# Sample states and memory attention of a gated-delta layer: units taken in pairs, state products over two row groups, gate scaling moved

## What was changed

The 64-partition halves of a chunk's memory attention are now issued together: `pair_scores`, `pair_out` and `pair_keep` take both units of a chunk, alternating the halves from matmul to matmul (`pair_scores` on rows 0-63 and 64-127, `pair_out` on columns 0-63 and 64-127), and the copy of the result is one of 128 partitions instead of two of 64. In `second`, keys `KdS` and errors `e` are held twice, on partitions 0-31 and 32-63; GpSimd masks 64x512 elements instead of 32x1024, and the 8 products alternate between the two row groups and two PSUM banks. ScalarE writes the errors twice, GpSimd makes `KdS` twice. The scaling of the last two gate chunks and the masks of head 1 move from the delta block into this one. The order of work on TensorE, ScalarE and VectorE is written out by hand.

```diff
-        def unit_scores(pe, u):
-            c, j = divmod(u, 2)
-            k = slice(64 * j, 64 * j + 64)
-            if u >= 2:
-                pe.wait_ge(m_x, u - 1)
+        def pair_scores(pe, c):
+            wait_after(pe, m_x, 2 * c)
             for a in range(2):
-                ins = TE.matmul(pp[j][:, 512 + a * MEM:512 + (a + 1) * MEM], qmT[k, a, c * P:(c + 1) * P], mem_kT[k, 0, a, :], start=True, stop=True)
+                for j in range(2):
+                    k = slice(64 * j, 64 * j + 64)
+                    ins = TE.matmul(pp[j][:, 512 + a * MEM:512 + (a + 1) * MEM], qmT[k, a, c * P:(c + 1) * P], mem_kT[k, 0, a, :], start=True, stop=True)
             ins.then_inc(m_s, 1)
...
-        def unit_out(pe, u):
-            pe.wait_ge(m_e, u + 1)
-            wait_after(pe, m_k, u)
-            j = u % 2
+        def pair_out(pe, c):
+            pe.wait_ge(m_e, 2 * c + 2)
+            wait_after(pe, m_k, c)
             for a in range(2):
                 for m in range(2):
-                    at = a * P + 64 * j
-                    ins = TE.matmul(pp[3][64 * j:64 * j + 64, 512 + a * P:512 + (a + 1) * P], mem_v[:, 0, m, at:at + 64], m_prT[:, 2 * a + m, :],
-                                    start=(m == 0), stop=(m == 1))
+                    for j in range(2):
+                        at = a * P + 64 * j
+                        pT = m_prT[j].rearrange("p (k t) -> p k t", t=P)
+                        ins = TE.matmul(pp[3][64 * j:64 * j + 64, 512 + a * P:512 + (a + 1) * P], mem_v[:, 0, m, at:at + 64], pT[:, 2 * a + m, :],
+                                        start=(m == 0), stop=(m == 1))
             ins.then_inc(m_o, 1)
...
-        def unit_keep(dve, u):
-            c, j = divmod(u, 2)
-            k = slice(64 * j, 64 * j + 64)
-            dve.wait_ge(m_o, u + 1)
-            V.tensor_copy(uT[k, 6:8, c * P:(c + 1) * P], pp[3][k, 512:512 + 2 * P].rearrange("p (a t) -> p a t", a=2)).then_inc(m_k, 1)
+        def pair_keep(dve, c):
+            dve.wait_ge(m_o, c + 1)
+            V.tensor_copy(uT[:, 6:8, c * P:(c + 1) * P], pp[3][:, 512:512 + 2 * P].rearrange("p (a t) -> p a t", a=2)).then_inc(m_k, 1)
...
-        KdS = head_tiles(ring[0], 4096)[0][0:NS]
-        e = KbS
+        KdS = head_tiles(ring[0], 4096)[0][0:2 * NS]
+        e = head_tiles(x_flat, 3072)[0][0:2 * NS]
...
-        km = [toks[0:NS, 1, 2 * k:2 * k + 2, :].rearrange("t c n -> t (c n)")[:, 0:DB * P].rearrange("t (b n) -> t b n", b=DB)
-              for k in range(2)]
+        km = [toks[0:2 * NS, 1, k, 0:DB // 2 * P].rearrange("t (b n) -> t b n", b=DB // 2) for k in range(2)]
+
+        def scale_gate(c):
+            zv = zs[:ROWS[c], c, :].rearrange("p (h d) -> p h d", d=P)
+            G.tensor_tensor(zv, zv, bc(g_on[:ROWS[c], :], 1, DN_H), ALU.mult)
...
-            G.tensor_tensor(km[k], bc(KdS[:, h, :], 1, DB), bc(const("col_of")[0:NS, :], 2, P), ALU.mult).then_inc(s_km, 1)
+            G.tensor_tensor(km[k], bc(KdS[:, h, :], 1, DB // 2), bc(const("col_of_halves")[0:2 * NS, :], 2, P), ALU.mult).then_inc(s_km, 1)
...
-                        for dst, src, f in (((KbS, 1, beG), (VbS, 2, beta)), (), ((KdS, 1, ekd),))[c - 1]:
+                        for dst, src, f in (((KbS, 1, beG), (VbS, 2, beta)), (), ((KdS[0:NS], 1, ekd), (KdS[NS:2 * NS], 1, ekd)))[c - 1]:
+                            if c == NC_P - 1:
+                                for g in range(2):
+                                    pool.wait_ge(d_D[g], NC_P)
+                                pool.wait_ge(s_g, kept_samples)
                             G.tensor_tensor(dst, tok[src][0:NS, NC_P, :].rearrange("p (h d) -> p h d", h=DN_H), bc(f[0:NS, NC_P, :], 2, P),
                                             ALU.mult).then_inc(s_g, 1)
-                    if c == NC_P - 1:
-                        pool.wait_ge(s_g, 3)
-                        pool.wait_ge(s_w, 1)
-                        sample_masks(0)
-                        sample_masks(1)
-                    else:
+                            kept_samples += 1
+                    if c < NC_P - 1:
                         scale_gate(c)
-                scale_gate(NC_P - 1)
-                scale_gate(NC_P)
+                pool.wait_ge(s_g, 4)
+                pool.wait_ge(s_w, 1)
+                sample_masks(0)
...
-                    TE.matmul(pp[3][o:o + NS, 0:P], sGT[:, h, :], e[:, h, :], start=True, stop=True)
-                    for b in range(DB):
-                        ins = TE.matmul(pp[b // 4][:, (b % 4) * P:(b % 4 + 1) * P], km[h % 2][:, b, :], e[:, h, :], start=True, stop=True)
+                    TE.matmul(pp[3][o:o + NS, 0:P], sGT[:, h, :], e[0:NS, h, :], start=True, stop=True)
+                    for b in range(DB // 2):
+                        for n in range(2):
+                            k = slice(NS * n, NS * n + NS)
+                            ins = TE.matmul(pp[n][:, b * P:(b + 1) * P], km[h % 2][k, b, :], e[k, h, :], start=True, stop=True)
                     ins.then_inc(s_second, 1)
 
-                unit_scores(pe, 0)
-                unit_scores(pe, 1)
+                pair_scores(pe, 0)
                 first(0)
+                first(1)
                 unit_turn(pe, 0)
-                unit_out(pe, 0)
-                unit_scores(pe, 2)
-                for h in range(DN_H):
-                    if h + 1 < DN_H:
-                        first(h + 1)
-                    unit_turn(pe, h + 1)
-                    second(h)
-                    unit_out(pe, h + 1)
-                    if h + 3 < UNITS:
-                        unit_scores(pe, h + 3)
-                unit_turn(pe, UNITS - 1)
-                unit_out(pe, UNITS - 1)
+                second(0)
+                unit_turn(pe, 1)
+                pair_scores(pe, 1)
+                first(2)
+                pair_out(pe, 0)
+                second(1)
+                unit_turn(pe, 2)
+                first(3)
+                unit_turn(pe, 3)
+                second(2)
+                pair_scores(pe, 2)
+                pair_out(pe, 1)
+                first(4)
+                unit_turn(pe, 4)
+                second(3)
+                unit_turn(pe, 5)
+                pair_scores(pe, 3)
+                first(5)
+                pair_out(pe, 2)
+                second(4)
+                unit_turn(pe, 6)
+                second(5)
+                unit_turn(pe, 7)
+                pair_out(pe, 3)
             def _(pool):
+                sample_masks(1)
                 for h in range(2, DN_H):
                     sample_masks(h)
+                    if h < 4:
+                        scale_gate(NC_P - 3 + h)
...
+                def keep_errors(h):
+                    act.wait_ge(s_first, h + 1)
+                    o = 2 * NS * (h % 2) + NS
+                    for n in range(2):
+                        ins = S.activation(e[NS * n:NS * n + NS, h, :], pp[2][o:o + NS, 0:P], ACT.Copy)
+                    ins.then_inc(s_e, 1)
...
+                def read(h):
                     o = 2 * NS * (h % 2)
                     dve.wait_ge(s_first, h + 1)
+                    V.tensor_scalar(rows_o[0:NS, NC_P, h * P:(h + 1) * P], pp[2][o:o + NS, 0:P], eG[0:NS, NC_P, h:h + 1], None, ALU.mult).then_inc(s_row, 1)
                     V.tensor_tensor(sS[h % SB], sS[h % SB], bc(dS[:, :, h], 2, P), ALU.mult).then_inc(s_dec, 1)
+
+                def update(h):
+                    o = 2 * NS * (h % 2)
                     orow = rows_o[0:NS, NC_P, h * P:(h + 1) * P]
-                    V.tensor_scalar(orow, pp[2][o:o + NS, 0:P], eG[0:NS, NC_P, h:h + 1], None, ALU.mult).then_inc(s_row, 1)
-                    unit_norm(dve, d_unit, h + 2)
                     dve.wait_ge(s_second, h + 1)
-                    dve.wait_ge(s_row, 2 * h + 1)
-                    V.tensor_tensor(orow, orow, pp[3][o:o + NS, 0:P], ALU.add).then_inc(s_row, 1)
                     dve.wait_ge(s_dec, h + 1)
                     for n in range(2):
                         w = sS[h % SB][:, 4 * n:4 * n + 4, :]
                         ins = V.tensor_tensor(w, w, pp[n][:, 0:512].rearrange("p (b v) -> p b v", b=4), ALU.add)
                     ins.then_inc(s_upd, 1)
-                    unit_keep(dve, h + 1)
-                    if h + 3 < UNITS:
-                        unit_max(dve, d_unit, h + 3)
-                unit_keep(dve, UNITS - 1)
+                    dve.wait_ge(s_row, 2 * h + 1)
+                    V.tensor_tensor(orow, orow, pp[3][o:o + NS, 0:P], ALU.add).then_inc(s_row, 1)
+
+                pair_max(dve, d_unit, 0)
+                unit_norm(dve, d_unit, 0)
+                read(0)
+                unit_norm(dve, d_unit, 1)
+                update(0)
+                pair_max(dve, d_unit, 1)
+                read(1)
+                unit_norm(dve, d_unit, 2)
+                pair_keep(dve, 0)
+                update(1)
+                unit_norm(dve, d_unit, 3)
+                read(2)
+                update(2)
```

(74 more changed lines are left out.)

## The program it belongs to

```
# samples: B = 8, 4 tokens, per head
e = u_i - w_i @ S                        # errors; u, w from the triangular solve
o = q_i @ S + qk_i @ e                   # output rows
S = S * d_i + k_i.T @ e                  # state update, per sample: (128 x 4) @ (4 x 128)
# prompt memory attention
s = einsum('blhd,bmhd->bhlm', q, mk) * MEM_HD ** -0.5
p = softmax(s, axis=-1)
mo = einsum('bhlm,bmhd->blhd', p, mv)
# later, the gate
o = rms_norm(o, g_onorm) * silu(z)
```

## The kernel as it stood

| what | before |
|---|---|
| median of 3 runs | 1611.39 us (1607.28 to 1642.58) |
| the profiled execution: its own time / its span | 1609.77 us / 1608.0 us |
| mean granted TensorE clock | 0.931 |
| PE / DVE / ACT / POOL busy, share of the span | 86% / 37% / 22% / 14% |
| L2132, experts: matmuls on 64-column halves, 256 columns, 1728 of them | 224.9 us busy, mean of one 402 ns |
| L1813: matmuls on all 128 columns, 512 columns, 256 of them | 114.9 us busy, mean of one 613 ns |

### Profiler output for the unedited kernel

How to read it: one execution, slowest core, us unless ns; L and a number is a source line. 1 busy time by engine, 2 the same in 40 slices (tenths; PEclk the granted TensorE clock), 3 DMA queues, 4 the chain that set the end, 5 groups by cost and what they waited for, 6 DMA issues and landing times. The chain is left out here.

```text
span 1608.0 us, 22031 instructions
## 1 busy us (share of the span) xinstructions
PE 1378.0 (86%) x8615; PEld 909.2 (57%) x8615; DVE 591.6 (37%) x1412; ACT 354.4 (22%) x943; POOL 222.2 (14%) x223
## 2 busy tenths in 40 slices
PE   6999999898879689978759999999878869998880
PEld 3688876686644555544426675666554355554440
DVE  3355537544621422311126444554341141231115
ACT  2144234242230111110112022234231101111102
POOL 0000000144200022222221001001000012222213
PEclk9999999798969879999988999999889969999996
DMA  9893021413345579999964104016155079999985
GB/s 314 250 211 121 34 85 21 112 41 128 111 166 211 215 267 381 381 391 402 398 235 158 38 1 197 1 66 228 39 205 235 2 302 337 381 396 402 403 320 189
DMA packets 119601, 336.77 MB, mean 209 GB/s; under 512 B 28885, under 2 KB 69437, under 8 KB 94623
## 3 DMA queue, kind: packets, MB, share of 16 engines
q1 hardware_dynamic: 103218, 283.29, 48.7%
q0 software_dynamic: 15040, 47.74, 8.3%
q10 hardware_dynamic: 1248, 4.46, 0.7%
HBM read 305.00 MB, written 46.17 MB: 218 GB/s over the span
## 5 line engine op out<-in xcount | busy, mean ns | idle before, releaser
L2132 PE MATMUL pp<-ring,uT 128*64 128x256 f32 x1728 | 224.9, 402 | 40.0 <-issue 32.6
L2132 PEld LDWEIGHTS pp<-ring,uT 128*64 128x64 f32 x1728 | 122.2, 138 | 134.1 <-issue 66.5
L555 PE MATMUL pp<-uT,ring 128*128 128x272 f32 x576 | 135.2, 393 | 0.9 <-PEq L359 0.9
L555 PEld LDWEIGHTS pp<-uT,ring 128*128 128x128 f32 x576 | 108.2, 190 | 22.0 <-issue 1.0
L1813 PE MATMUL pp<-ring,uT 128*128 128x512 f32 x256 | 114.9, 613 | 4.3 <-PEq L135 4.3
L2171 DVE COPY uT<-pp 128x128 f32<-128x128 f32 x64 | 18.7, 292 | 237.6 <-PE pp L2142 237.6
L2153 PE MATMUL pp<-ring,uT 128*64 128x512 f32 x432 | 101.8, 592 | 1.2 <-ACT uT L2183 1.2
L2177 ACT ACTIVATE uT<-pp 128x128 f32<-128x128 f32 x64 | 17.7, 277 | 368.4 <-PE pp L2132 368.4
L2307 POOL DMA_INDIRECT expert_rows<-uT,row_of_slot x64 | 64.7, 1011 | 239.1 <-ACT uT L2183 239.1
L1813 PEld LDWEIGHTS pp<-ring,uT 128*128 128x128 f32 x256 | 50.2, 197 | 67.8 <-issue 67.8
L2302 POOL DMA_INDIRECT consts<-normed_rows,token_of_slot x64 | 61.0, 954 | 177.6 <-PE pp L2120 145.7
(11 more groups left out here) (613 smaller groups left out, 2210.2 us busy)
## 6 DMA issues: line engine op xcount, KB each, us to landing
ring<-in_w_exp_gate SPq DMA_DIRECT2D x54, 1024.0 KB, 21.7
ring<-in_w_exp_up SPq DMA_DIRECT2D x54, 1024.0 KB, 28.2
ring<-in_w_exp_down SPq DMA_DIRECT2D x54, 1024.0 KB, 28.5
expert_rows<-consts SPq DMA_DIRECT2D x1, 12544.0 KB, 64.1
ring<-in_w_in_a SPq DMA_DIRECT2D x4, 3072.0 KB, 14.9
scaled_rows<-in_w_exp_gate SPq DMA_DIRECT2D x10, 1024.0 KB
scaled_rows<-in_w_exp_up SPq DMA_DIRECT2D x10, 1024.0 KB
scaled_rows<-in_w_exp_down SPq DMA_DIRECT2D x10, 512.0 KB, 23.9
```

The lines of the kernel that those rows point to most:

```text
L555: TE.matmul(pp[n % 2][:, at], w[:, j, ct * P:(ct + 1) * P], uT[:, j, t], start=(j == 0), stop=(j == DJ - 1))
L2132: ins = TE.matmul(pp[0][q * SLOTS:(q + 1) * SLOTS, b * 512:b * 512 + 2 * P], xT[b][:, j, :], w[:, :, j, q, :], start=(j == 0), stop=(j == ...
```

## Timing with the edit

Change in run time: -1.1%.

| | before | after |
|---|---|---|
| median | 1626.69 us (4 runs, 1607.28 to 1642.58) | 1591.30 us (4 runs, 1589.42 to 1593.44) |
| ratio | | 0.9888, 95% interval 0.9855 to 0.9921 |
| profiled execution, time / span | 1609.77 / 1608.0 us | 1593.44 / 1591.6 us |
| mean granted clock | 0.931 | 0.930 |
| first mask of head 0 to next block | 67.24 us | 51.74 us |

The ratio leaves out two runs of before at 1642 us that were disturbed and rests on its two others, so it, and not the difference of the medians, is the size of the effect: 1.1%, 13 to 23 us, some 18. The profiled spans differ by 16.4 us.

What follows compares the result with a forecast made beforehand. The prediction took TensorE as the limit where the change acts, busy 42.07 of 48 us. From 1611.4 us it took 5 for the hand-over and 10 for the block, giving 1596 us, range 1587 to 1607.

Steps and rivals of the forecast that it cites:

- Each halves: 14 us less of TensorE.: Rewritten block: with halves overlapping two by two, key products, scores and outputs (12.3, 8.9, 8.7 us) fall to 6 + 4 + 4.
- Not all arrives; the block is 10 us shorter.: Rewritten block: of 14 us off TensorE, waits between chained engines leave the 57 us block 10 us shorter.
- TensorE's busy time in the block from 50 to 36 us: Rewritten block: taking 14 us off TensorE's 50 leaves 36, beside 35 on VectorE.
- queues wait for each other as forecast: Rewritten block: with in-order queues and maximum, exponential, normalising and transposing chained between engines, each turn will show waits.
- The engines can pass 5 us earlier, and the moved work should be hidden.: Hand-over from delta block: moving gates and head 1's masks saves 5 us; that work then runs hidden beside TensorE.
- the 2 us that the forecast took off VectorE for copies: Rewritten block: VectorE's 37 us of work falls by only about 2 for copies, to 35.
- the sum: Whole kernel: 1611.4 us less 5 at the hand-over and 10 in the block gives 1596.
- The store's tail stays.: End of the block: the last state's store must land before the block ends and still follows near the end, so its tail remains.

## Looking back

### Where the prediction held, and the step of it that failed

The measured time is 1591.3 us against a forecast of 1596 and a range of 1587 to 1607; the ratio, 0.9888 (0.9855 to 0.9921), says some 18 us where 15 were forecast. In the traces the stage took 15.5 us less, 5.0 at the hand-over and 10.5 in the block, against 5 and 10. That these two agree so well is partly luck, as their parts show below.

**Main cause.** TensorE's work in this block was its limit, and the change made it 12.4 us shorter (busy 51.87 to 39.49 us) by running matmuls of two row groups or two column halves side by side; besides, the engines no longer wait 5 us for GpSimd before the block. The first is shown for the products: with only these spread over two row groups in the old kernel, a head's products went from 2.05 to 1.16 us, the block from 56.9 to 52.0, and the kernel's ratio to before was 0.9929. So the 15.5 us come in three steps, each a difference between two traces: 6.7 for the products over two row groups (5.0 in the block, 1.7 by masks of half the size ahead of it), 3.3 more for units in pairs with the new order of the queues (1.2 of them because the last store landed sooner), and 5.5 more for the moved gate scaling and masks (3.3 at the hand-over, 2.2 in a block that then began at full clock). The products are the largest part. The Trainium skill, "TensorEngine Tiling (Array Packing)", section "Key Properties", says that different tiles can run their weight loads and matmuls in parallel, and its section "Theoretical Speedup" has up to 2x for a tiling factor of two; the trace agrees in kind, with 1.77x for two row groups (2.05 to 1.16 us).

**"Each halves: 14 us less of TensorE."** The masked products, the scores and the unit outputs were each to take half their time once neighbours alternate. Right in mechanism, and 12.4 us in size. The groups went from 12.3, 8.9 and 8.7 us to 7.8, 5.5 and 5.8; at full clock each turn does halve for scores (eight instructions in 1.13 us, before four) and outputs (sixteen in 1.09, before eight), the products go to 1.16 from 2.05, and the rest is the clock, granted 0.92 over the old block and 0.86 over the new one.

**"Not all arrives; the block is 10 us shorter."** 10.5, but the parts are others. Taking the three steps apart, the alternating matmuls, the pairs and the new order gave 8.3 us (5.0 and 3.3), 1.2 of these behind the last store; 2.2 came with a start at full clock, which the forecast did not have. Without that start, 10 would have been some 2 us too many. The forecast took TensorE's busy time in the block from 50 to 36 us; it was 51.9 and became 39.5 of 46.4 us. VectorE, at 34.9, has a like load, and queues wait for each other as forecast. In the old order nearly all of the products' 5.3 us showed; in the new one, with products issued group after group again, 1.7 of 3.3 us.

**"The engines can pass 5 us earlier, and the moved work should be hidden."** The first half is right, though masks of half the size alone already give 1.7 of the 5.0 us; the second is not. With the gate scaling and one head's masks moved alone in the old kernel, the hand-over lost 5.0 us and the block gained 1.6; the timed ratio, 1.0012 (0.9964 to 1.0059), shows no clear gain. TensorE waited for the first unit's chain, and a stretch at half clock followed later. VectorE pays beside GpSimd: with the same instructions it was busy 37.4 us in that block, before 34.8, and in the new kernel 34.9 with the moved work and 32.9 with it put back. So the 2 us that the forecast took off VectorE for copies were lost again. In the kernel after a 128x2 operation that mostly takes 0.17 us took 1.19, beside the moved gate scaling (L1187) and a mask:

```profile
383.76 1.80 POOL L1187 TENSOR_TENSOR z_rows<-z_rows,g_on 128x768 f32<-128x768 f32 x1
...
385.08 1.19 DVE L1051 TENSOR_SCALAR unit_stat<-unit_stat 128x2 f32<-128x2 f32 x1
385.53 0.72 POOL L1197 TENSOR_TENSOR qkv_rows<-qkT,consts 128x256 f32<-128x256 f32 x1
```

It ends at 386.27, with GpSimd's second operation (386.25). The Trainium skill, "SBUF — State Buffer", section "Summary: rules for kernel authors", says that when VectorE is in its two-port mode, the second of it and GpSimd to issue is blocked until the first has finished. The trace agrees in that VectorE's operation is held while GpSimd works, but it ended with GpSimd's second operation and not with the one that ran first (385.56), and no run tells the mode.

**The clock was left out of the sum.** This is the step that failed: the forecast priced the moved work at the idle time of the hand-over, 5 us, counted it as hidden afterwards, and had no term for the clock. With the moved work put back into the new kernel the hand-over grew by 3.3 us and the block by 2.2 more; its first 10 us were granted 0.68 and did 64 matmul instructions, where the new kernel has 1.00 and 85. By the second pair of scores the kernel with the work put back was already 2.9 us behind. So where the sum has 5 the traces have 7.2: 5.0 at the hand-over (1.7 by the smaller masks, 3.3 by what moved) and 2.2 by the start of the block. The rest gave 8.3 where 10 were forecast, and the two misses nearly cancel. Whether the stop causes the low clock stays open: three kernels with a hand-over of 8.6 to 10.3 us all began at 0.62 to 0.70, but so did two of the five with 5.3 us. Against the gain stands what the forecast did not see either: in the new kernel the clock falls to 0.56 for 7.7 us in the middle, after TensorE had been busy 5.26 of 7.10, and to 0.60 at the end.

**"The store's tail stays."** It did not: from the issue of the last store to the next block 5.1 us passed before and 4.0 after. Before, the last VectorE copy ended 3.2 us ahead of the next block, and SyncE waited 4.2 us for the store. After, SyncE waited 2.7 us, and the last copy ends 0.28 us ahead of the next block: the last unit's copy sits in ScalarE's queue behind the squares of the last head. Both ends now nearly meet; that moving the squares back would gain nothing for that reason was not tried.

**What stays open.** Why the last store landed 1.5 us sooner: with the products alone changed SyncE still waited 4.2 us, with only the gate scaling moved in the old kernel 2.7. How much of the 3.3 us comes from taking units in pairs and how much from the order of the queues: issuing the matmuls group after group left the scores' overlap whole and part of the others'. Also, each step rests on one traced execution of each of its two kernels, and a start at low clock moves a block by some 2 us. The 2 to 3 us by which the timed gain exceeds the traced 15.5 lie within its interval.

### What to carry to other kernels

Where TensorE is busy in every turn of a loop and its operands fill 32 or 64 rows or columns, lay the operands so that neighbouring matmuls fall on different groups: the turn shortens by what they overlap, as long as TensorE stays the limit. Price moved work from three rows: the stop that goes, what it does to the clock on either side, and what it costs the engine that it now runs beside. A gain of 5 us against runs that scatter by 1% is read from a distance between two fixed events inside the traces.

### What the runs showed of the hardware

- Matmuls issued group after group still overlap where the group changes. Eight score instructions on rows 0-63 and then 64-127 took 1.14 us, as alternating, though four alone take 1.13; sixteen products took 1.71 us, between 2.05 on one row group and 1.16 alternating. At the change three to five instructions' worth of time is hidden.
- TensorE's granted clock in the first 10 us of the block was 0.62 to 0.70 in three kernels in which all engines had waited for GpSimd, and 1.00 in the kernel after, in which they had not; but 0.67 in two others that had not waited either. In one of the short hand-overs it was 0.50 for 9.3 us later, after 7 us with TensorE busy 4.22. In these traces the low stretch moved more readily than it went. With only the gate scaling moved, executions of one kernel went from 1601.8 us at a mean granted clock of 0.935 to 1623.8 us at 0.917.
- VectorE's 128x2 operation stretched from 0.17 to 1.19 us beside GpSimd, ending with GpSimd's operation. Over a block, GpSimd's moved work added 2.1 to 2.6 us to VectorE's busy time.
- The store of the last state, 512 KB, kept SyncE waiting 4.2 us in two kernels and 2.7 to 3.0 in the six others; no run shows why.
